# SSD scan: skip term and gate per head group on VectorE, and the first group norm taken inside the scan

## The chip, the cores and the metric

The kernel runs on one core of a Trainium2 chip. The metric is the device time of one execution in microseconds (us). Engines are named as the profile names them: PE is TensorE's matmul, PEld its weight load, DVE VectorE, ACT ScalarE, POOL GpSimd, SP the engine that issues most DMAs.

## What is computed

Two layers of a hybrid backbone run on 384 tokens (128 of context, 256 latent): an attention layer and a bidirectional Mamba-2 (SSD) layer, each followed by a mixture of experts. The change lies in the second half of the SSD layer alone, which is, cut to what matters:

```python
y_f, s_f = ssd_chunk_scan(xs, dt[:, :, 0], a[0], bmat, cmat, s0_f)
y_b, s_b = ssd_chunk_scan(flip(xs), flip(dt[:, :, 1]), a[1], flip(bmat), flip(cmat), s0_b)
y = y_f + flip(y_b) + xs * p['d'][:, None]                     # skip term
y = y.reshape(bsz, n, SSD_DI) * silu(z)                        # gate
y = rmsnorm(y.reshape(bsz, n, SSD_G, SSD_DI // SSD_G))         # 4 norm groups of 512 features
y = y.reshape(bsz, n, SSD_DI) * p['norm_g']
return y @ p['w_out'], ...
```

There are 32 heads of 64 features (2048 features, 16 chunks of 128 partitions), 4 norm groups, and 3 token tiles of 128.

## The kernel before

**The scan.** Features lie on partitions, tokens run along the free axis; `xf` holds the 16 chunks x 384 tokens of the convolved x, and y is written over it. The scan goes over 8 head groups `hg` of 4 heads (2 chunks each), and in each over 3 token tiles `t`; `n = 3*hg + t`. Every engine has its own list of work in a fixed order, written out by hand, with semaphores between the engines. PSUM banks are given out ahead of time by `plan_jobs` (L171): the scan's jobs go round 4 banks, the gate's projections `z` have two of their own.

Per head group, PE runs `outputs(hg, t)` (L2766) for the three tiles, called y_0, y_1 and y_2 below, and between them parts of work for the next group: `gate_steps` (the z projection, 16 steps of 3 matmuls per group), `turned(hg+1)` (transposes of x, and once per two head groups of B, with the C-B product) and `states(hg+1)`. Each `outputs` first multiplies a diagonal matrix `dskip` with `xf` (`skip`, L2772, line of the matmul L2776), which opens the accumulation, and adds the scan's terms to it (L2803). A matmul of fp32 operands stands in the trace as two.

For each `n` the decay matrix goes through several engines. SP fetches `rowb` (L723); DVE takes a minimum into `seg` (`clamped`, L2147, line L2155); ACT takes the exponential of `seg` (8 pieces, L1423) and of `rowb` (L1429); POOL multiplies `rowb` with C (L909); DVE multiplies `seg` with the masked C-B product (L2188); PE uses the result in `outputs`. DVE's list per `n` is: mask `seg` (L2188), once per two groups the masked C-B product (L2128, L2129), `gated` for the tile before (L2096, line L2106), `clamped(n+2)`; at t=0 also the next state and one half of the gate (L2164), at t=2 the low parts of the next z weights (`z_low`, L2171) and the other half of the gate. ACT's list at t=1 ends with the copies of the transposed x (`turned_out`, L1380), the two `dskip` diagonals of the next group (`skip_weights`, L1393, line L1398) and a quarter of the z weights' high part; then comes the exponential of t=2.

The head groups are alike but for one thing: the odd ones (1, 3, 5) hold the extra work on B and C for the two groups after them.

**After the scan.** When every y is gated (`y_ready`), ACT squares the chunks of norm group 0 and PE sums them over partitions (`group_sum`, L2831 for group 0, L2834 for the others, where DVE has added the four chunks first, L2214). ACT takes the inverse root (L970, L973), DVE multiplies (L2221), ACT and POOL split the result in a high and a low part (L1475, L924), and PE multiplies with the output weights (`out_chunks`; three matmuls per chunk and output job, L2249 to L2251). Three output jobs (so0 to so2) run interleaved over the 16 chunks; the other five follow one by one, and the weights of the fourth, sow3, can be split (ACT L942, DVE L2231) only when so0 is finished, since they take its weights' place. PE's order of this part is

```python
group_sum(0)
group_sum(1)
...
for g in range(SSD_G):
    out_chunks(range(SPL), g)
    if g + 2 < SSD_G:
        group_sum(g + 2)
```

## Time and profile before

| | |
|---|---|
| median of 3 runs | 1138.96 us (1138.81 to 1142.57) |
| the profiled execution | 1137.76 us, its span 1135.9 us |
| mean granted TensorE clock | 0.971 of full speed |
| busy, share of the span | PE 92%, PEld 73%, DVE 63%, ACT 57%, POOL 25% |
| the scan (first to last `outputs`) | about 694.5 to 837.8 us |
| the rest up to the last output matmul of the layer | up to 921.7 us |

All stretches are in us from the span's start. The span is the time between the first and the last instruction that the profiler recorded; some 1.9 us of the execution lie around it. Busy shares are averages over stages with different limits, so each stage has to be read by itself: which engine waits, and for whom. In the timeline each row is a start, a duration, engine, line, operation, tiles and shapes, a count of merged instructions, and in brackets the idle time of the engine before it and what ended that.

### The profile page before, as it was taken

How to read it: one execution, taken by the hardware profiler on the slowest of the kernel's cores; microseconds unless marked ns; L12 is line 12 of the kernel's file. 1: busy time of each engine (PE TensorE's matmuls, PEld its weight loads, DVE VectorE, ACT ScalarE, POOL GpSimd, SP SyncE). 2: the span in 40 equal slices, each digit the busy share in tenths (PEclk: the TensorE clock that was granted, in tenths of full speed). 3: DMA queues.
4: the chain of work that ended last, by engine and by line, in shares of the span. 5: the costliest groups of instructions: out<-in, count | busy, mean ns of one | idle time of the engine just before them, and what ended most of it. 6: DMA issues, size and time to landing. Idle time of an engine off the chain costs nothing.

```text
span 1135.9 us, 16858 instructions
## 1 busy us (share of the span) xinstructions
PE 1048.4 (92%) x5704; PEld 825.8 (73%) x5704; DVE 713.9 (63%) x1184; ACT 647.8 (57%) x1180; POOL 280.0 (25%) x235
## 2 busy tenths in 40 slices
PE   3899988999989999999699998999969989999997
PEld 1585654446947788887489997899859956788885
DVE  0553593434356899987555665778765125798994
ACT  2523543336254788886556447787865343688870
POOL 0440730002302000000616664344545601000000
PEclk9899999899998999999899999999989999999999
DMA  9554448994039999996513337565530306999963
GB/s 384 213 217 154 170 181 328 410 356 154 9 138 349 402 411 411 411 411 262 181 38 115 112 130 241 153 190 160 177 121 4 145 17 238 371 410 410 410 267 130
DMA packets 86367, 266.71 MB, mean 235 GB/s; under 512 B 7328, under 2 KB 39584, under 8 KB 73248
## 3 DMA queue, kind: packets, MB, share of 16 engines
q1 hardware_dynamic: 78496, 243.30, 56.6%
q0 software_dynamic: 2880, 12.58, 2.9%
q10 hardware_dynamic: 4928, 10.01, 2.4%
q8 instruction: 37, 0.61, 0.2%
q14 instruction: 26, 0.21, 0.1%
HBM read 245.68 MB, written 15.47 MB: 230 GB/s over the span
## 4 chain that ended last, share of the span: by engine, by line
PE 68%; DVE 9%; DMA 8%; ACT 6%; issue 4%; POOL 3%; ACTq 0%; SPq 0%; POOLq 0%; DVEq 0%
PE bank L2249 16%; PE bank L2250 15%; PE bank L2251 15%; PE bank L2273 3%; PE bank L2531 2%; PE bank L2803 2%; DMA new_kr<-kr 2%; POOL wlo L784 2%; DMA h_blk<-h_rows,tok_of 2%; DMA asq<-lam 2%; PE bank L2506 1%; PE bank L2295 1%; ACT whi L942 1%; ACT seg L1423 1%; DMA y_tok<-y_rows,slot_of 1%
## 5 line engine op out<-in xcount | busy, mean ns | idle before, releaser
L784 POOL TENSOR_TENSOR wlo<-raw,whi 128x512 fp32r<-128x512 f32 x112 | 150.4, 1377 | 233.5 <-ACT whi L942 227.6
L2249 PE MATMUL bank<-hhi,whi 128*128 128x384 f32 (+1 forms) x504 | 179.8, 357 | 12.2 <-DVE hlo L1558 10.1
L2250 PE MATMUL bank<-hlo,whi 128*128 128x384 f32 (+1 forms) x504 | 172.3, 342 | 0.0
L2251 PE MATMUL bank<-hhi,wlo 128*128 128x384 f32 (+1 forms) x504 | 171.9, 341 | 0.0
L1951 DVE TENSOR_TENSOR wlo<-raw_more,whi 128x1024 fp32r<-128x1024 f32 x108 | 128.9, 1221 | 18.9 <-ACT whi L1205 17.2
L1951 DVE TENSOR_TENSOR wlo<-raw,whi 128x1024 fp32r<-128x1024 f32 x108 | 128.1, 1218 | 8.3 <-ACT whi L1205 5.7
L1205 ACT CAST whi<-raw_more 128x1024 fp32r<-128x1024 f32 x108 | 111.4, 1049 | 34.6 <-PE bank L2251 29.5
L1205 ACT CAST whi<-raw 128x1024 fp32r<-128x1024 f32 x108 | 111.2, 1053 | 19.1 <-PE bank L2251 11.1
L2249 PE MATMUL bank<-whi,blk_hi 128*128 128x512 f32 x288 | 115.4, 401 | 1.9 <-DVE wlo L1951 1.9
L2250 PE MATMUL bank<-wlo,blk_hi 128*128 128x512 f32 x288 | 114.5, 397 | 0.0
L2251 PE MATMUL bank<-whi,blk_lo 128*128 128x512 f32 x288 | 114.4, 397 | 0.0
L2249 PEld LDWEIGHTS bank<-hhi,whi 128*128 128x128 f32 (+1 forms) x504 | 95.1, 189 | 26.4 <-issue 15.1
L2250 PEld LDWEIGHTS bank<-hlo,whi 128*128 128x128 f32 (+1 forms) x504 | 95.5, 190 | 0.8 <-issue 0.5
L2251 PEld LDWEIGHTS bank<-hhi,wlo 128*128 128x128 f32 (+1 forms) x504 | 95.4, 189 | 0.5
L813 POOL DMA_INDIRECT y_tok<-y_rows,slot_of x6 | 5.6, 937 | 338.6 <-POOLq L810 337.4
L1791 DVE SCALAR_TENSOR_TENSOR x<-bank,mod,x 128x128 f32<-128x128 f32 x96 | 34.4, 411 | 66.8 <-PE bank L2251 40.4
L942 ACT CAST whi<-raw 128x2048 fp32r<-128x2048 f32 x29 | 54.9, 1904 | 35.9 <-PE bank L2251 23.1
L2249 PEld LDWEIGHTS bank<-whi,blk_hi 128*128 128x128 f32 x288 | 54.5, 189 | 15.4 <-DVE wlo L1951 2.5
L2251 PEld LDWEIGHTS bank<-whi,blk_lo 128*128 128x128 f32 x288 | 54.5, 189 | 13.3
L2250 PEld LDWEIGHTS bank<-wlo,blk_hi 128*128 128x128 f32 x288 | 54.4, 189 | 12.9
L909 POOL TENSOR_TENSOR rowb<-rowb,bc 128x512 f32<-128x512 f32 x32 | 44.2, 1400 | 71.9 <-ACT rowb L1429 71.9
L2249 PE MATMUL bank<-whi,ht_hi 128*128 128x512 f32 x144 | 59.2, 411 | 1.1 <-DVE ht_lo L1963 1.1
(361 smaller groups left out, 2066.4 us busy)
## 6 DMA issues: line engine op xcount, KB each, us to landing
raw<-experts SPq DMA_DIRECT2D x108, 512.0 KB, 10.2
raw_more<-experts SPq DMA_DIRECT2D x108, 512.0 KB, 10.2
raw<-stream SPq DMA_DIRECT2D x50, 1024.0 KB, 5.0
modw<-wide_mods SPq DMA_DIRECT2D x34, 1024.0 KB, 9.0
rowb<-acs_rows SPq DMA_DIRECT2D x48, 256.0 KB, 4.9
raw<-zw SPq DMA_DIRECT2D x8, 1024.0 KB, 8.1
shared<-shared SPq DMA_DIRECT2D x6, 1024.0 KB, 5.8
h_next<-h_blk SPq DMA_DIRECT2D x9, 512.0 KB, 9.1
```

Source lines behind the costliest of these rows:

```text
L784: ins = pool.tensor_tensor(wlo[:, q % SPL, w], raw[:, pos % RAW, w], whi[:, q % SPL, w].bitcast(F32), ALU.subtract)
L909: pool.tensor_tensor(e4, e4, bc[:, 4 + hg // 2, t * P:(t + 1) * P].unsqueeze(1).to_broadcast([P, 4, P]), ALU.mult).then_inc(ce_ready, 1)
L942: act.copy(whi[:, q % SPL, :], raw[:, pos % RAW, :]).then_inc(hi_done, 1)
L1205: act.copy(unit(whi, j), raw_unit(j)).then_inc(ls.e_hi, 1)
L1791: ins = dve.scalar_tensor_tensor(x[:, kc, a:e], bk(job)[:, a:e], modcol(layer, section, kc, cls), x[:, kc, a:e], ALU.mult, ALU.add)
L1951: dve.tensor_tensor(unit(wlo, j), raw_unit(j), unit(whi, j).bitcast(F32), ALU.subtract).then_inc(ls.e_lo, 1)
L2249: pe.matmul(dst, whi_, xhi_, start=first, stop=False)
L2250: pe.matmul(dst, whi_, xlo_, start=False, stop=False)
L2251: return pe.matmul(dst, wlo_, xhi_, start=False, stop=last)
L2273: ins = pe.matmul(bank[MOD_BANK][32 * grp:32 * grp + 32, :], silc[:, m_, :], w[:, grp * 512:(grp + 1) * 512], start=m_ == 0, stop=m_ == KC ...
L2531: ins = pe.matmul(dst, w[:, c, kc, :], hn[:, kc, :], start=kc == 0, stop=kc == KC - 1)
L2803: ins = pe.matmul(dst[64 * p_:64 * p_ + 64, c * P:(c + 1) * P], lhs, rhs, start=False, stop=j >= len(terms) - 2, skip_group_check=True)
```

## The change

- The skip term leaves PE. `outputs` no longer multiplies `dskip` with `xf`; the first two scan terms open the accumulation instead. DVE adds the term when it takes y out of PSUM: `skipped` runs two operations of 128x128 (one per chunk, each with its own scalar) in place of the one of 128x256 in `gated`. ACT no longer makes the diagonals.
- The gate is applied once per head group, by one DVE operation of 128x768 after the third tile, with both inputs in SBUF. The factor 0.5 is dropped; the norm's epsilon becomes 4 times as large (`eps4`) in its place.
- The first norm group moves into the scan. POOL squares its four chunks in head groups 3 to 6 (`first_sq`), PE sums them between y_0 and y_1 of the last head group, ACT loads the table for the logarithm and takes the inverse root there, and DVE normalizes the four chunks (`normed(0)`) before it masks the last tile.
- After the scan, `group_sum(g+1)` stands in the middle of `out_chunks(g)` in place of ahead of it by one group. Only the last two chunks are sorted by output job, where the last four were.
- The load of the weights for so1 is issued one tile earlier, and buffers and PSUM banks of the last jobs are placed otherwise.

```diff
@@ plan_jobs
-        add([f"y{hg}_0"] + (turned(hg + 1) if more else []) + [f"y{hg}_1"] + ([f"z{2 * hg + 2}"] if more else []) +
+        add([f"y{hg}_0"] + (turned(hg + 1) if more else ["N_y0"]) + [f"y{hg}_1"] + ([f"z{2 * hg + 2}"] if more else []) +
...
@@ sync
-                if t == 2 and hg + 3 < Z_PIECES + 2:
+                if t == 2 and hg + 3 < Z_PIECES + 1:
                     load_z(hg + 3)
+                if n == TILES * (2 * SSD_G - 2) + 1:
+                    load_z(Z_PIECES + 1)
@@ gpsimd, at the end of each head group
+                if 3 <= hg < 7:
+                    c = hg - 3
+                    pool.wait_ge(gated_ready, c // 2 + 1)
+                    pool.tensor_tensor(first_sq[c][:, :], xf[:, c, :], xf[:, c, :], ALU.mult).then_inc(ysq_ready, 1)
@@ scalar
-                    act.activation(dskip[hg % 2 * 2 + c][:, :], k("ident"), ACT.Copy,
-                                   scale=v("ssd_d", 2 * hg + c, 1)).then_inc(dskip_ready, 1)
...
+                        if hg == 2 * SSD_G - 1:
+                            exp_and_log()
                     if t == 1:
                         if hg + 1 < 2 * SSD_G:
                             turned_out(hg + 1)
-                            skip_weights(hg + 1)
+                        else:
+                            inverse_root(yrs[:, 0, :], JOB["N_y0"], NTOK, 512, "eps4")
                         z_high(hg + 2, 0)
...
+                        if hg == 2 * SSD_G - 1:
+                            finished(act, JOB[f"st{hg}_1"])
+                            gated_high(0)
+                            gated_high(1)
+                            group_squares(1)
@@ vector
-                ins = dve.scalar_tensor_tensor(xf[:, both, ts], bk(n)[:, 0:2 * P].rearrange("p (c l) -> p c l", c=2),
-                                               0.5, z[:, gates, ts], ALU.mult, ALU.mult)
+                for c in range(2):
+                    xt = xf[:, 2 * hg + c, ts]
+                    ins = dve.scalar_tensor_tensor(xt, xt, v("ssd_d", 2 * hg + c, 1), bk(n)[:, c * P:(c + 1) * P],
+                                                   ALU.mult, ALU.add)
                 took(ins, n)
...
+                if t == TILES - 1:
+                    for c in (2 * hg, 2 * hg + 1):
+                        taken(dve, JOB[f"z{c}"])
+                    both, slots = slice(2 * hg, 2 * hg + 2), slice(2 * hg % 4, 2 * hg % 4 + 2)
+                    dve.tensor_tensor(xf[:, both, :], xf[:, both, :], z[:, slots, :], ALU.mult).then_inc(gated_ready, 1)
...
+                if n == TILES * 2 * SSD_G - 2:
+                    normed(0)
@@ tensor
-                skip(0)
                 pe.wait_ge(seg_masked, 2 * n + 2)
...
-                    if c:
-                        skip(1)
...
-                                        start=False, stop=j >= len(terms) - 2, skip_group_check=True)
+                                        start=j < 2, stop=j >= len(terms) - 2, skip_group_check=True)
...
                     turned(hg + 1)
+                else:
+                    group_sum(0)
...
-                if g == SSD_G - 1:
+                if g == SSD_G - 1 and c1 == 4:
                     steps.sort(key=lambda step_: step_[1])
...
-            group_sum(0)
-            group_sum(1)
...
-            for g in range(SSD_G):
-                out_chunks(range(SPL), g)
-                if g + 2 < SSD_G:
-                    group_sum(g + 2)
+            out_chunks(range(SPL), 0, 0, 2)
+            group_sum(1)
+            out_chunks(range(SPL), 0, 2, 4)
+            for g in range(1, SSD_G):
+                out_chunks(range(SPL), g, 0, 2)
+                if g + 1 < SSD_G:
+                    group_sum(g + 1)
+                out_chunks(range(SPL), g, 2, 4)
```

DVE where head group 5 goes over into 6, before: from the release of tile 1 of group 5 to the masking of tile 1 of group 6 (`bank` is PSUM, `s_135` and `s1a` are scan states).

```order
L2106 SCALAR_TENSOR_TENSOR xf<-bank,z 128x2x128
L2155 TENSOR_TENSOR seg_121<-rowb,bank 128x512 x2
L2171 TENSOR_TENSOR wlo<-raw,whi 128x512 x2
L2164 SCALAR_TENSOR_TENSOR z<-z,bank 128x384
L2171 TENSOR_TENSOR wlo<-raw,whi 128x512 x2
L2188 TENSOR_TENSOR seg_120<-seg_120,bank 128x512 x2
L2106 SCALAR_TENSOR_TENSOR xf<-bank,z 128x2x128
L2155 TENSOR_TENSOR seg_122<-rowb,bank 128x512 x2
```

The same place after the change (L2114 is `skipped`, L2123 the gate, L2168 `clamped`, L2184 `z_low`, L2177 half the gate's function, L2210 the mask):

```order
L2114 SCALAR_TENSOR_TENSOR xf<-xf,vec,bank 128x128 x2
L2168 TENSOR_TENSOR seg_120<-rowb,bank 128x512 x2
L2184 TENSOR_TENSOR wlo<-raw,whi 128x512 x2
L2177 SCALAR_TENSOR_TENSOR z<-z,bank 128x384
L2184 TENSOR_TENSOR wlo<-raw,whi 128x512 x2
L2210 TENSOR_TENSOR seg_119<-seg_119,bank 128x512 x2
L2114 SCALAR_TENSOR_TENSOR xf<-xf,vec,bank 128x128 x2
L2123 TENSOR_TENSOR xf<-xf,z 128x768
L2168 TENSOR_TENSOR seg_121<-rowb,bank 128x512 x2
```

Each release of a tile has one more operation, and the gate of the whole head group stands ahead of `clamped`, the next state and the mask of tile 1.

ACT at the last head group, before: from the exponential of tile 1 to the first squares.

```order
L1423 ACTIVATE seg_121<-seg_121,dts 128x128 x8
L1429 ACTIVATE rowb<-rowb 128x512 x2
L1360 CAST whi<-raw 128x512
L1423 ACTIVATE seg_122<-seg_122,dts 128x128 x8
L1360 CAST whi<-raw 128x512 x3
L964 ACT_TABLE_LOAD
L1463 ACTIVATE ysq<-xf 128x384 x4
```

The same place after the change (`yrs` is the inverse root, L1419 the high part of a normalized chunk, L1415 the squares of norm group 1):

```order
L972 ACT_TABLE_LOAD
L1436 ACTIVATE seg_120<-seg_120,dts 128x128 x8
L1442 ACTIVATE rowb<-rowb 128x512 x2
L978 ACTIVATE yrs<-bank,kon 128x384
L981 ACTIVATE yrs<-yrs 128x384
L1368 CAST whi<-raw 128x512
L1436 ACTIVATE seg_121<-seg_121,dts 128x128 x8
L1368 CAST whi<-raw 128x512 x3
L1419 CAST yhi<-xf 128x384 x2
L1415 ACTIVATE ysq<-xf 128x384 x4
```

The table load and the inverse root now stand ahead of the exponentials of tiles 1 and 2 of the last head group.

DVE at the last head group, after the change, from the mask of tile 1 to the first sums of squares (L2197 is `normed`):

```order
L2210 TENSOR_TENSOR seg_120<-seg_120,bank 128x512 x2
L2114 SCALAR_TENSOR_TENSOR xf<-xf,vec,bank 128x128 x2
L2197 SCALAR_TENSOR_TENSOR xf<-xf,vec,yrs 128x384 x4
L2210 TENSOR_TENSOR seg_121<-seg_121,bank 128x512 x2
...
L2184 TENSOR_TENSOR wlo<-raw,whi 128x512 x4
...
L2123 TENSOR_TENSOR xf<-xf,z 128x768
L2238 TENSOR_TENSOR ysq<-ysq 128x384 x3
```

Before, nothing stood between the release of tile 0 and the mask of tile 2.

## Rows read from the trace of the kernel before

**Rows 1.** Windows: stretch, its us, then each engine's busy us (instructions), PEclk, DMA.

```profile
690.00:838.00 148.00, 139.53 (x1311) 127.32 (x1309) 116.39 (x201) 115.59 (x316) 67.67 (x68) 0.98 0.57 173
...
880.00:900.00 20.00, 20.00 (x116) 20.00 (x115) 0.93 (x3) 6.43 (x5) 15.78 (x14) 1.00 0.54 208
```

**Rows 2.** Timeline of PE: `outputs` of head groups 3 and 4, start of 5.

```profile
754.46 0.61 PE L2803 MATMUL bank<-seg,xtok 128*64 128x128 f32 x8
754.90 0.39 PE L2776 MATMUL bank<-xf,dskip 128*64 128x128 f32 x4
755.12 0.61 PE L2803 MATMUL bank<-seg,xtok 128*64 128x128 f32 x8
...
766.33 0.44 PE L2776 MATMUL bank<-xf,dskip 128*64 128x128 f32 x4 [0.41 <-DVE bank L2129]
...
773.50 0.61 PE L2803 MATMUL bank<-seg,xtok 128*64 128x128 f32 x8
...
778.46 0.61 PE L2803 MATMUL bank<-seg,xtok 128*64 128x128 f32 x8
...
791.05 0.61 PE L2803 MATMUL bank<-seg,xtok 128*64 128x128 f32 x8
```

**Rows 3.** Timeline of DVE from head group 3 into 4.

```profile
772.12 1.27 DVE L2188 TENSOR_TENSOR seg<-seg,bank 128x512 f32<-128x512 f32 x2
...
777.08 1.28 DVE L2188 TENSOR_TENSOR seg<-seg,bank 128x512 f32<-128x512 f32 x2
```

**Rows 4.** Groups of DVE by form: count, busy us and mean ns, idle before.

```profile
L1951 DVE TENSOR_TENSOR wlo<-raw_more,whi 128x1024 fp32r<-128x1024 f32 x108 | 128.9, 1221 | 18.9 <-ACT whi L1205 17.2
L2188 DVE TENSOR_TENSOR seg<-seg,bank 128x512 f32<-128x512 f32 x48 | 31.8, 682 | 24.7 <-ACT seg L1423 24.7
L2106 DVE SCALAR_TENSOR_TENSOR xf<-bank,z 128x256 f32<-128x256 f32 x24 | 10.0, 417 | 0.1
L1791 DVE SCALAR_TENSOR_TENSOR x<-bank,mod,x 128x128 f32<-128x128 f32 x24 | 8.3, 346 | 26.2 <-PE bank L2251 14.9 <-PE bank L2656 8.3 <-PE bank L2664 3.0
```

**Rows 5.** Timeline of ACT at tile 1 of head group 3.

```profile
760.86 0.70 ACT L1398 ACTIVATE dskip<-kon,vec 128x128 f32<-128x128 f32 x2
```

**Rows 6.** Timelines of POOL and DVE where they run at the same time.

```profile
769.82 3.53 POOL L909 TENSOR_TENSOR rowb<-rowb,bc 128x512 f32<-128x512 f32 x2 [6.44 <-ACT rowb L1429]
805.88 3.00 POOL L909 TENSOR_TENSOR rowb<-rowb,bc 128x512 f32<-128x512 f32 x2 [4.66 <-ACT rowb L1429]
806.43 3.00 DVE L2171 TENSOR_TENSOR wlo<-raw,whi 128x512 fp32r<-128x512 f32 x2
```

**Rows 7.** Timeline of PE: a wait; windows of the stretch right behind it.

```profile
247.48 0.63 PE L2286 MATMUL bank<-kon,modrow 128*128 128x128 f32 x4 [1.44 <-ACT modrow L958]
248.50:251.70 3.20, 3.20 (x14) 1.07 (x16) 1.35 (x3) 1.84 (x4) 0.00 (x0) 0.50 0.69 271
```

**Rows 8.** Timeline of ACT: a table load, and what follows it at once.

```profile
687.09 1.28 ACT L1409 ACT_TABLE_LOAD   x1
688.38 0.49 ACT L1368 ACTIVATE z<-bank 128x384 f32<-128x384 f32 x1
```

**Rows 9.** Timelines of the engines in the last head group and after it.

```profile
832.40 2.46 ACT L1423 ACTIVATE seg<-seg,dts 128x128 f32<-128x128 f32 x8
843.77 2.21 DVE L2221 SCALAR_TENSOR_TENSOR xf<-xf,vec,yrs 128x384 f32<-128x384 f32 x4 [4.78 <-ACT yrs L973]
849.12 1.62 PE L2834 MATMUL bank<-ysq,kon 128*128 128x384 f32 x2 [6.56 <-DVE ysq L2214]
850.78 0.58 ACT L970 ACTIVATE yrs<-bank,kon 128x384 f32<-128x384 f32 x1 [3.75 <-PE bank L2834]
854.05 4.98 POOL L924 TENSOR_TENSOR ylo<-xf,yhi 128x384 fp32r<-128x384 f32 x4 [3.27 <-ACT yhi L1475]
874.74 1.91 ACT L942 CAST whi<-raw 128x2048 fp32r<-128x2048 f32 x1 [3.78 <-PE bank L2251]
879.03 0.19 PEld L2249 LDWEIGHTS bank<-yhi,whi 128*128 128x128 f32 x1 [0.47 <-DVE wlo L2231]
```

More of the change, by code:

```diff
@@ L228, in plan_jobs @@
     for n in range(at):
-        b = gates.get(n, turn % (CORE_BANKS if n in core else SCAN_BANKS if n in scan else JOB_BANKS))
+        b = fixed.get(n, turn % (CORE_BANKS if n in core else SCAN_BANKS if n in scan else JOB_BANKS))
         where.append((b, uses[b]))
         uses[b] += 1
-        if n not in gates:
+        if n == job["N_y3"] or n not in fixed:
             turn = b + 1
@@ L1405, in third_high, with group_squares, gated_high @@
                 act.copy(whi[:, X_SPL, quarter(i)], third_raw[:, quarter(i)]).then_inc(third_hi, 1)
+            def group_squares(g):
+                act.wait_ge(gated_ready, 2 * (g + 1))
+                if g == 1:
+                    finished(act, JOB["z15"])
+                if g >= 2:
+                    finished(act, JOB[f"N_y{g - 2}"])
+                for c in range(4 * g, 4 * g + 4):
+                    act.activation(ysq[:, c % 8, :], xf[:, c, :], ACT.Square).then_inc(ysq_ready, 1)
+            def gated_high(c):
+                act.wait_ge(yn_ready, c + 1)
+                act.copy(yhi[:, c, :], xf[:, c, :]).then_inc(yhi_ready, 1)
             bias3 = dts[:, 7, :].rearrange("p (t d) -> p t d", t=TILES)
-            skip_weights(0)
             act.add_instruction(mybir.InstLoadActFuncSet(name=nc.get_next_instruction_name(),
@@ L1454, in _ @@
             act.sem_inc(hi_done, SPL)
-            exp_and_log()
-            act.wait_ge(y_ready, 2 * SSD_G * TILES)
-            def group_squares(g):
-                if g >= 2:
-                    finished(act, JOB[f"N_y{g - 2}"])
-                for c in range(4 * g, 4 * g + 4):
-                    act.activation(ysq[:, c % 8, :], xf[:, c, :], ACT.Square).then_inc(ysq_ready, 1)
-            group_squares(0)
-            for g in range(SSD_G):
+            finished(act, JOB[f"y{2 * SSD_G - 1}_2"])
+            gated_high(2)
+            gated_high(3)
+            for g in range(1, SSD_G):
                 if g >= 2:
                     act.wait_ge(yn_ready, 4 * (g - 1))
-                inverse_root(yrs[:, g % 2, :], JOB[f"N_y{g}"], NTOK, 512)
+                inverse_root(yrs[:, g % 2, :], JOB[f"N_y{g}"], NTOK, 512, "eps4")
                 if g + 1 < SSD_G:
@@ L2177, in _, with normed @@
             clamped(1)
+            def normed(g):
+                taken(dve, JOB[f"N_y{g}"])
+                r = yrs[:, g % 2, :]
+                for c in range(4 * g, 4 * g + 4):
+                    dve.scalar_tensor_tensor(xf[:, c, :], xf[:, c, :], v("ssd_g", c, 1), r, ALU.mult,
+                                             ALU.mult).then_inc(yn_ready, 1)
             gate(0)
@@ L2770, in outputs @@
                 taken(pe, JOB[f"xt{hg}_1"])
-                pe.wait_ge(dskip_ready, 2 * hg + 2)
-                def skip(c):
-                    for p_ in range(2):
-                        cols = slice(64 * p_, 64 * p_ + 64)
-                        pe.matmul(dst[cols, c * P:(c + 1) * P], dskip[hg % 2 * 2 + c][:, cols],
-                                  xf[:, 2 * hg + c, t * P:(t + 1) * P], start=True, stop=False, skip_group_check=True)
-                skip(0)
                 pe.wait_ge(seg_masked, 2 * n + 2)
@@ L2810, in _, with group_sum @@
             states(0)
+            def group_sum(g):
+                dst = opened(JOB[f"N_y{g}"])[:, 0:NTOK]
+                if g == 0:
+                    for c in range(4):
+                        pe.wait_ge(ysq_ready, c + 1)
+                        ins = pe.matmul(dst, ones, first_sq[c][:, :], start=c == 0, stop=c == 3)
+                else:
+                    pe.wait_ge(ysq_added, 3 * g)
+                    ins = pe.matmul(dst, ones, ysq[:, 4 * g % 8, :], start=True, stop=True)
+                ins.then_inc(jobs_done, 1)
             for hg in range(2 * SSD_G):
@@ L2816, in _ @@
                     turned(hg + 1)
+                else:
+                    group_sum(0)
                 outputs(hg, 1)
@@ L2825, in _ @@
                     gate_steps(2 * hg + 3, 6, KC)
-            def group_sum(g):
-                dst = opened(JOB[f"N_y{g}"])[:, 0:NTOK]
-                if g == 0:
-                    for c in range(4):
-                        pe.wait_ge(ysq_ready, c + 1)
-                        ins = pe.matmul(dst, ones, ysq[:, c, :], start=c == 0, stop=c == 3)
-                else:
-                    pe.wait_ge(ysq_added, 3 * g)
-                    ins = pe.matmul(dst, ones, ysq[:, 4 * g % 8, :], start=True, stop=True)
-                ins.then_inc(jobs_done, 1)
             def out_parts(i):
@@ L2840, in out_parts, with out_chunks @@
                 return wh, wl
-            def out_chunks(jobs, g):
-                steps = [(kc, i) for kc in range(4 * g, 4 * g + 4) for i in jobs]
-                if g == SSD_G - 1:
+            def out_chunks(jobs, g, c0=0, c1=4):
+                steps = [(kc, i) for kc in range(4 * g + c0, 4 * g + c1) for i in jobs]
+                if g == SSD_G - 1 and c1 == 4:
                     steps.sort(key=lambda step_: step_[1])
```

60 lines of the change are left out of this document (25 added, 35 removed).

## The prediction

> **What bounds the kernel now.** I read the busy shares by stretch first, then the order of work inside one head group, then the end of the scan. Over the scan PE is busy for 139.5 of 148 us, DVE for 116.4 and ACT for 115.6 [rows 1]. PE is the bound, but two engines stand close behind, and the order in which they hand work to each other decides. From y_0 of head group 3 to y_0 of group 4 it takes 773.50 - 754.46 = 19.04 us, from there to group 5 791.05 - 773.50 = 17.55 us [rows 2]. In an odd group (19.04) PE waits 0.41 us for DVE before y_2 [rows 2], and at the start of the next group DVE ends the mask of tile 0 at 772.12 + 1.27 = 773.39, 0.11 us before PE uses it [rows 2, 3]. The mask of tile 1 ends at 777.08 + 1.28 = 778.36, again 0.10 us before PE uses it at 778.46 [rows 2, 3]. So at the start of an even group DVE has no slack: what DVE gets more of there, PE waits for. In an odd group DVE has a lead at y_0, gained in the even group before.
>
> **What the change takes from PE and ACT.** Each `outputs` loses two sets of four skip matmuls; one set takes 755.12 - 754.90 = 0.22 us of PE's stream [rows 2]. Eight groups x three tiles x two chunks make 48 sets and 48 x 0.22 = 10.6 us of PE's time, 1.3 us per head group. ACT loses two diagonals per group, 0.70 us with their overlap, about 0.6 us of its stream, and they lie directly ahead of the exponential of tile 2 [rows 5].
>
> **What it gives to DVE.** Two operations of 128x128 with a PSUM input and a scalar from memory cost 0.346 us each in the nearest form, starting some 0.26 us apart, 0.61 us for both, against 0.417 us for the one of 128x256 [rows 4]: 0.19 us more per tile. The gate of 128x768 does not occur in the trace; it lies between 128x512 (0.682 us) and 128x1024 (1.221 us, part of it waits) [rows 4]. Midway gives 0.95 us, some 0.87 us of DVE's stream. Per head group that is 3 x 0.19 + 0.87 = 1.44 us, 11.5 us over eight groups: more than PE loses.
>
> **Even groups (2, 4, 6).** Between the masks of tiles 0 and 1 DVE took 778.36 - 773.39 = 4.97 us. One release (0.19) and the gate (0.87) come in between: 6.03 us, so y_1 starts 6.1 us after y_0 where it started 4.96 us after. PE itself would need 4.96 - 2 x 0.22 = 4.52, so it waits 1.6 us. From y_1 to the next y_0 PE was the bound (791.05 - 778.46 = 12.59 us) and saves four sets, 0.9 us. An even group takes 6.1 + 11.7 = 17.8 us: **0.2 us more**, three times. With the gate at the price of 128x512 it is 0.1 us less, at that of 128x1024 0.5 us more.
>
> **Odd groups (3, 5).** Here the path runs from y_0 over the transposes, ACT's copies and exponential, the mask of tile 2, the C-B product, the low parts of the z weights to the mask of tile 0 of the next group. It loses 0.22 us on PE and 0.6 on ACT, and gains 0.19 on DVE. But the low parts then collide with POOL. In group 3 DVE's second pair began just as POOL's multiplication of `rowb` did (769.82) and the mask followed at 772.12, 2.3 us later; in group 5 POOL began 0.55 us ahead of the pair, which then ended at 806.43 + 3.00 = 809.43, 3.55 us after POOL's start [rows 3, 6]. POOL's start hangs on ACT and does not move against the mask of tile 2, while DVE's pair begins 0.19 us later. So group 3 falls into the state of group 5: + 1.2 us, in which the 0.19 is contained, together **+ 0.4**. Group 5 is in that state already and gets the - 0.8 in full.
>
> **Groups 0 and 1.** Group 0 is free of DVE and gains 0.8 us by the two savings on PE and ACT; group 1 then has DVE with no lead, its second transposes wait for the PSUM bank of y_0, and it gives back 0.6. I take - 0.2 for both. The scan by these terms: - 0.2 + 3 x 0.2 + 0.4 - 0.8 = 0. **PE's 10.6 us turn into waits.**
>
> **TensorE's clock.** New waits are not free. After a wait of 1.44 us the granted clock was 0.50, that is 1.2 GHz in place of 2.4, over 248.50 to 251.70 [rows 7]; 3.2 us at half speed cost up to 1.6 us where PE is the bound. The change makes six waits of 1.4 to 2 us in the scan (the start of groups 2, 4 and 6, and their y_1). Some will fall short of a drop, some of the loss falls into the next wait: between 0 and 6 x 1.6 = 9.6 us, and I take **+ 2**.
>
> **The end.** Before, the first output matmul came right behind `group_sum(1)`, whose two matmuls ran from 849.12 to 850.74 [rows 9]. Tile 2's exponential in the last head group began at 832.40 and ended at 834.86 [rows 9]. Now a table load lies ahead of it, 1.28 us, the next activation 0.01 us behind it [rows 8], and the inverse root, two activations of which the first takes 0.58 us [rows 9], 1.1 us together. So the root is ready near 834.3 and tile 2's exponential ends near 837.2. But DVE first normalizes four chunks, 2.21 us [rows 9], with both inputs in SBUF, while POOL multiplies `rowb`: I let POOL hold it up twice, by the 1.2 us found above. It is done near 838.9, the mask of tile 2 near 839.7, its release 0.8 us later, and four low parts of weights (two such operations take 1.27 us [rows 3]), partly held up, near 843.7. The first output matmul comes near 843.8, some 6 us earlier. Then it loses again, in three ways.
> - The sum of group 1 stands behind two chunks and waits for DVE's last release, gate and three additions, which end near 848.5.
> - Each further group's sum now has two chunks as cover, where it had four: 18 matmuls at 20/116 = 0.17 us [rows 1], 3.1 us. From a sum's end at 850.74 to the end of the first low part at 854.05 + 1.25 it takes 4.6 us [rows 9]. So PE waits 1.4 us at groups 1 and 2 each, little at group 3, which squares nothing more.
> - so0 is now finished 12 matmuls, 2.1 us, before so2, where it was 24, 4.1 us. The weights of sow3 need 879.03 - 874.74 = 4.3 us on ACT and DVE after it, and PE waited 0.47 us for them [rows 9]; now 2.3 us.
>
> By this sum so2 ends at 875.1 and sow3 begins at 877.4, where it began at 879.03 [rows 9]: - 1.7. For the clock behind these waits I add 1.2: **- 0.5**. What follows, the last five output jobs and the second mixture of experts, is not touched and moves with it.
>
> By the Trainium skill, ScalarE: Activation LUTs, What ACT_TABLE_LOAD costs, a change of table takes some 1.28 us for the load and as much again for a drain, 2.66 us in all. Going by that, the estimate for the end would be 1.4 us later. The trace disagrees: 1.28 us, and the next activation follows at once [rows 8].
>
> **Edits costed at nothing.** POOL's four squares, some 1 to 1.3 us each, lie in its waits for ACT; without that cover they would delay `rowb`. The earlier load of so1's weights only helps, and the other PSUM banks of the last jobs are free by then.
>
> **Sum.** 0 + 2 - 0.5 = + 1.5 us. The profiled execution took 1137.76 us, 1.86 of them around its span; it would become 1139.3. The median of the runs shown lies 1.2 us higher, so I predict **1140.5 us**. A measurement of this kernel can tell about 0.5%, 5.7 us, from no change.
>
> **Rivals.**
> 1. *DVE's additions are hidden and PE stays the bound.* Then the scan gains its 10.6 us, and with the end's 0.5 it is 1138.96 - 11.1 = 1127.9 us. For it: DVE has 31.6 us of the scan idle [rows 1]. Against it: the idle time lies ahead of tile 2, where ACT is late (24.7 us in all [rows 4]), not ahead of tiles 0 and 1. A half of it would be 1133. Chance of 0.5% or more: 0.16.
> 2. *The clock drops after every new wait.* Place: y_0 and y_1 of groups 2, 4 and 6 and the three waits behind the scan. Price: nine times 1.6 = 14.4, against a sum of - 1.7 without the clock: 1151.7 us. It decides from about five drops on (8 - 1.7 = 6 us). For it: a wait of 1.44 us has done it [rows 7]. Against it: two of the waits in a pair lie close, and what PE loses ahead of a wait is absorbed there. Chance 0.22.
> 3. *The first norm does not start the output earlier*, since y_2 of the last head group waits behind it on DVE and ACT; the new covers are short all the same. Then the end costs 6 us more than in my sum, 1146.5; I count it half to the forecast, half to the slower side.
> 4. *The change doesn't do what it says.* The order of the instructions shows that it does; no chance.
>
> The forecast, within 0.5%, gets 0.62. The range leaves out some 1 in 10 on either side: at the low end most of rival 1 beyond a half of its gain, 1132; at the high end rival 2 beyond two thirds, 1149.
>
> **What would show it.** PE waits of about 1.5 us before y_1 of even groups and before y_0 of groups 2, 4 and 6, both for DVE's mask; 17.8 us from y_0 of group 4 to y_0 of group 5, 19.4 from group 3 to 4; the first output matmul some 6 us nearer to the start of the last head group; waits of 1.4 us for POOL's low parts at chunks 4 and 8; a wait of over 2 us before sow3. If PE shows no waits at the masks, the DVE step is wrong and rival 1 holds; if the clock is low in many stretches of the scan, rival 2.

## The result, and the profile after

The changed kernel takes 1137.07 us (median of 12 runs) where the kernel before took 1139.86 us (12 runs on the same chip); the ratio is 0.9973, with a 95% interval of 0.9962 to 0.9985. It is about 3 us **faster**. Forecast was 1.5 us more, 1140.5 us from the 1138.96 that was shown; the range of 1132 to 1149 holds the time, but the sign is wrong, by more than the measurement is uncertain.

The windows of the scan, from its first matmul to the end of the last z projection (z15), before and after the change (columns as in [rows 1]: PE, PEld, DVE, ACT, POOL):

```profile
698.69:828.09 129.40, 127.74 (x1187) 117.11 (x1189) 101.26 (x175) 99.34 (x271) 58.65 (x59) 0.99 0.58 173
696.00:826.68 130.68, 119.48 (x1023) 108.78 (x1025) 113.66 (x202) 96.09 (x257) 61.80 (x63) 0.98 0.57 174
```

PE lost 8.3 us of work and 164 matmuls, DVE gained 12.4 us, and the stretch is no shorter: PE's work has become waits. Timeline of PE at the first outputs of head groups 2, 3, 4 and 5, and of DVE at the mask of tile 1 of group 2:

```profile
734.59 1.09 PE L2813 MATMUL bank<-seg,xtok 128*64 128x128 f32 x16 [1.89 <-DVE seg L2210]
739.18 1.28 DVE L2210 TENSOR_TENSOR seg<-seg,bank 128x512 f32<-128x512 f32 x2
740.66 0.66 PE L2813 MATMUL bank<-seg,xtok 128*64 128x128 f32 x8 [1.48 <-issue]
...
752.39 1.09 PE L2813 MATMUL bank<-seg,xtok 128*64 128x128 f32 x16
...
771.85 1.09 PE L2813 MATMUL bank<-seg,xtok 128*64 128x128 f32 x16 [1.81 <-DVE seg L2210]
777.97 0.66 PE L2813 MATMUL bank<-seg,xtok 128*64 128x128 f32 x8 [1.53 <-issue]
...
789.69 1.09 PE L2813 MATMUL bank<-seg,xtok 128*64 128x128 f32 x16
```

The bracket at a row's end is the idle time ahead of it. The waits stand where they were expected, ahead of y_0 and y_1 of the even groups: 1.48 and 1.53 us ahead of y_1 (about 1.5 expected), 1.89 and 1.81 us ahead of y_0, a little more. Ahead of y_1 the trace names no releaser; DVE's mask ends at 739.18 + 1.28 = 740.46, 0.2 us before PE begins. Group 3 takes 771.85 - 752.39 = 19.46 us (19.4 forecast), group 4 789.69 - 771.85 = 17.84 us (17.8 forecast).

The end of the scan on PE, to be read against [rows 9]: the last tile, the first output matmul, the sum of norm group 1, chunks 4, 8 and 12, the fourth output job:

```profile
838.49 1.12 PE L2813 MATMUL bank<-seg,xtok 128*64 128x128 f32 x8 [4.63 <-DVE seg L2210]
...
842.28 0.69 PE L2270 MATMUL bank<-yhi,whi 128*128 128x384 f32 x1
...
847.38 0.88 PE L2829 MATMUL bank<-ysq,kon 128*128 128x384 f32 x2 [1.07 <-DVE ysq L2238]
...
853.06 0.45 PE L2270 MATMUL bank<-yhi,whi 128*128 128x384 f32 x1 [1.62 <-POOL ylo L932]
...
862.00 0.44 PE L2270 MATMUL bank<-yhi,whi 128*128 128x384 f32 x1 [1.68 <-POOL ylo L932]
...
869.93 0.45 PE L2270 MATMUL bank<-yhi,whi 128*128 128x384 f32 x1 [0.68 <-POOL ylo L932]
...
878.81 0.45 PE L2270 MATMUL bank<-yhi,whi 128*128 128x384 f32 x1 [2.26 <-DVE wlo L2252]
```

Nearly all of this is what the forecast describes, and none of it makes the kernel faster. I therefore cut each profiled execution into stretches by PE's first and last matmuls (us; "rest" runs from the last output matmul to the end of the span):

| | scan starts | scan, to the end of z15 | z15 to first output | outputs | rest |
|---|---|---|---|---|---|
| before | 698.69 | 129.40 | 21.88 | 71.73 | 214.20 |
| after | 696.00 | 130.67 | 15.61 | 79.19 | 211.43 |

The three stretches that the change rewrites took 223.01 us and now take 225.47. The gain lies ahead of them (2.7 us) and behind them (2.8 us), in code that the diff does not show. Is either real? That is what the experiments ask first.

### The profile page after: what moved, and what is told of

It reads as the page before. It is cut to its first block, busy times and chain, and to the rows that moved or that the text cites. A ratio compares the mean times of both kernels' runs of the same rounds, so it can differ in the third digit from the quotient of the medians.

```text
span 1132.9 us, 16495 instructions
## 1 busy us (share of the span) xinstructions
PE 1030.0 (91%) x5512; PEld 810.3 (72%) x5512; DVE 733.2 (65%) x1216; ACT 642.5 (57%) x1160; POOL 283.1 (25%) x239
## 4 chain that ended last, share of the span: by engine, by line
PE 64%; DVE 12%; DMA 9%; ACT 7%; issue 5%; POOL 3%; ACTq 0%; SPq 0%; POOLq 0%; DVEq 0%
PE bank L2270 15%; PE bank L2272 15%; PE bank L2271 15%; PE bank L2294 3%; PE bank L2552 2%; DMA new_kr<-kr 2%; DVE wlo L2184 2%; POOL wlo L788 2%; DMA h_blk<-h_rows,tok_of 2%; PE bank L2813 2%; DMA asq<-lam 2%; PE bank L2527 1%; ACT whi L950 1%; ACT seg L1436 1%; PE bank L2316 1%
```

## The experiments

Eleven kernels were run, in three sets, each set on one chip beside the kernel before. Their stretches, in the order in which they are spoken of:

| | ratio to before (95%) | scan starts | scan | z15 to first output | outputs | rest |
|---|---|---|---|---|---|---|
| e1, after again | 0.998 (0.9964 to 0.9996) | 695.75 | 130.66 | 15.62 | 79.18 | 211.49 |
| e3, before, wider table | 1.0004 (0.9987 to 1.002) | 696.41 | 130.50 | 21.79 | 72.24 | 215.86 |
| e2, skip half alone | 1.0026 (1.0009 to 1.0043) | 696.36 | 131.84 | 25.33 | 71.66 | 213.61 |
| e4, after, gate late | 0.997 (0.9953 to 0.9987) | 701.00 | 127.65 | 16.12 | 80.91 | 211.62 |
| e5, before, new banks | 0.9977 (0.9959 to 0.9994) | 698.25 | 130.35 | 21.78 | 72.20 | 211.42 |
| e6, after, old banks | 1.0002 (0.9985 to 1.002) | 696.98 | 129.08 | 15.62 | 79.20 | 214.32 |
| e7, e4 with quarters | 0.9939 (0.9917 to 0.9962) | 695.73 | 127.30 | 16.12 | 76.88 | 210.37 |
| e8, norm behind mask | 1.002 (1.0003 to 1.0036) | 698.71 | 130.27 | 17.65 | 79.86 | 211.51 |
| e9, e5 with quarters | 0.9979 (0.9963 to 0.9995) | 699.52 | 130.33 | 21.79 | 71.77 | 211.39 |
| e10, norm half alone | 0.9986 (0.9968 to 1.0004) | 696.54 | 128.80 | 15.69 | 79.62 | 212.05 |
| e11, e10 with quarters | 0.9958 (0.9944 to 0.9972) | 696.59 | 129.85 | 15.46 | 75.51 | 212.69 |

### Is the difference outside the change real? e1 and e3

e1 is the changed kernel once more, without an edit.

> The changed kernel as it is, once more: a second profiled execution and a second set of times. Theory A (the gain lies outside the changed stretch and is the same in every execution): again about -3 us against the kernel before, and the stretch from the first matmul of the scan to the last output matmul again 2 to 3 us longer than before (223.0 us there), with the part ahead of the scan some 3 us shorter (before: 698.7 us to the scan) and the second mixture of experts some 3 us shorter (before: 214.2). Theory B (executions differ by 2 to 3 us in the parts that wait for DMA, and the profiled execution of the changed kernel, 1134.7 us, was a lucky one): the median again about -3 us, but the part ahead of the scan is up to 3 us longer in this profile than in the first, while the changed stretch differs by less than 0.5 us between the two.

The ratio is 0.998. Its profile repeats the scan, the outputs and the rest within 0.1 us, and the part ahead within 0.3. e3 adds to the kernel before the one column of the table, and nothing else:

```diff
-("rank16", 16), ("rank4", 4)]
+("rank16", 16), ("rank4", 4), ("eps4", 1)]
```

> The kernel before with one column more in its table of constants (4 x epsilon, which nothing reads): the changed kernel carries it too, and with it every later input lies elsewhere in memory. If the gain outside the changed stretch comes from where the inputs lie: about -3 us, with the part ahead of the scan near 695.5 us in place of 698.7. If not: same as before within 1 us; its profile then is one more sample of how far the untouched parts vary from one execution to the next.

It is the same as before (1.0004), so where the inputs lie in memory gives nothing. The start of its scan is 2.3 us earlier than in the other profile of the same work, and over all thirteen profiles that start lies anywhere from 695.73 to 701.00. **The part ahead of the scan varies by 5 us from execution to execution**, so the 2.7 us found there say nothing. The rest is another matter: 214.20 and 215.86 in the two kernels of before, 211.43 and 211.49 in the two of after. That does not look like chance: theory B holds for the part ahead of the scan, theory A for the rest.

### What is different behind the scan? e5 and e6

In the second mixture of experts PE has a wait before the change that it does not have after it. Before the change, first PE's timeline with DVE's row for the shared expert's last product, then the windows row of the stretch behind (PEclk is the third number from the end):

```profile
962.55 6.64 PE L2531 MATMUL bank<-hn,shared 128*128 128x384 f32 x16
...
969.30 0.55 DVE L1933 TENSOR_TENSOR p<-sg,bank 128x384 f32<-128x384 f32 x1 [1.84 <-PE bank L2531]
...
971.06 0.49 PE L2249 MATMUL bank<-whi,blk_hi 128*128 128x512 f32 x1 [1.87 <-DVE wlo L1951]
```

```profile
972.00:975.30 3.30, 3.30 (x10) 2.53 (x9) 1.21 (x3) 1.04 (x1) 0.00 (x0) 0.50 1.02 395
```

After the change, the same place:

```profile
963.04 7.02 PE L2552 MATMUL bank<-hn,shared 128*128 128x384 f32 x16
969.61 0.69 PE L2270 MATMUL bank<-whi,blk_hi 128*128 128x512 f32 x1
...
970.17 0.55 DVE L1944 TENSOR_TENSOR p<-sg,bank 128x384 f32<-128x384 f32 x1 [2.22 <-PE bank L2552]
```

The first matmul of the first expert comes 1.87 us behind the shared expert's last before the change, and ahead of DVE's multiplication `p` after it. The reason stands in lines of PE's program that the change does not touch: the experts' first products go into a fixed bank (`U_BANK` is 0), and PE waits for DVE if the last product of the shared expert happens to lie there.

```
def up_taken(b):
    if BANK_OF[last_up][0] == b:
        taken(pe, last_up)
up_taken(U_BANK)
```

`plan_jobs` deals the banks out in rotation, `turn = b + 1`. The change gives N_y1 to N_y3 fixed banks and puts N_y0 into the scan, so every later job stands three banks on: the shared expert's fourth product (`shu1_3`) was in bank 0 and is in bank 3. e5 makes this shift alone, in the kernel before, for all the jobs from the second mixture of experts on:

```diff
         if n not in gates:
             turn = b + 1
+        if n == job["so7"]:
+            turn = 0
```

> The kernel before, with nothing changed but the PSUM banks of the jobs from the second mixture of experts on: they rotate on from bank 0 in place of bank 3, as they do after the change. So the fourth product of the shared expert lies in bank 3 in place of bank 0, and bank 0 is the one into which the first expert's products go. Theory C (half of the gain is this bank): PE's wait for DVE of 1.9 us before the first expert's first matmul is gone, and the low clock behind it too (972.0 to 975.4); the part behind the last output matmul takes 211.5 us in place of 214.2 to 215.9, and the kernel about 3 us less than before (0.9974). Rival (the second mixture of experts is shorter for another reason, or varies by itself): same as before within 1 us, the part behind the last output matmul still 213.5 to 216.

e6 takes it back in the changed kernel:

```diff
-            turn = b + 1
+            turn = 3 if n == job["so7"] else b + 1
```

> The changed kernel with the banks from the second mixture of experts on as they were before the change (from bank 3, the shared expert's fourth product in bank 0). Theory C: PE waits 1.9 us again before the first expert's first matmul, the part behind the last output matmul takes 214 to 216 us in place of 211.5, and the gain of the change is gone: 3 us slower than the changed kernel, the same as the kernel before within 1.5 us. Rival: still 2 to 3 us faster than the kernel before.

Both came as theory C had it. e5 is faster than before (0.9977) and has the rest at 211.42; e6 is the same as before (1.0002) and has it at 214.32. PE's timelines at the first expert, e5 and then e6:

```profile
963.90 6.70 PE L2533 MATMUL bank<-hn,shared 128*128 128x384 f32 x16
970.14 0.69 PE L2251 MATMUL bank<-whi,blk_hi 128*128 128x512 f32 x1
```

```profile
962.27 6.80 PE L2552 MATMUL bank<-hn,shared 128*128 128x384 f32 x16
970.96 0.49 PE L2270 MATMUL bank<-whi,blk_hi 128*128 128x512 f32 x1 [1.89 <-DVE wlo L1962]
```

Over the kernels with the old banks (before, e2, e3, e6) the rest takes 214.50 us in the mean, over the nine with the new ones (the rest of the table and the first profile of after) 211.55: **2.95 us**. Of these 1.87 are waiting; the low clock behind the wait, 3.3 us at half speed, is gone too and can account for the other 1.1. One thing stays open: DVE's `p` ends at 969.85 and PE's matmul begins 1.2 us later. The trace names as releaser a low part of weights that DVE begins at 969.77 and ends at 970.99. PE does not need it there: after the change and in e5 the same matmul begins (969.61, 970.14) before DVE begins that low part (970.64, 971.17). In PE's program the reading of the number of blocks and the start of a loop stand at this place; no run shows what they cost.

By the Trainium skill, PSUM — Partial Sum Buffer, PSUM bank collisions raise a hardware error, accesses to PSUM are to be guarded by bank and quadrant, or more simply by bank. This kernel guards them by bank, and the rows show the price where a planner moves two unrelated jobs into one bank.

### The two halves of the change. e2 and e10

e2 is the kernel before with the skip term and the gate per head group on DVE, and nothing of the norm's half:

```diff
-                skip(0)
...
-                gated((n - 1) // TILES, (n - 1) % TILES)
+                skipped((n - 1) // TILES, (n - 1) % TILES)
...
-            act.wait_ge(y_ready, 2 * SSD_G * TILES)
+            act.wait_ge(gated_ready, 2 * SSD_G)
```

> Only the first half of the change: VectorE adds the skip term and applies the gate per head group; the first norm stays behind the scan as before, and so do the order of the output chunks and the banks. My terms without the clock term: 0 for the scan, so 1.000 of before (within 1.5 us), with PE waiting about 1.5 us before y_1 of groups 2, 4 and 6. If the clock term of the prediction is real: +2 us. If the gain of the whole change comes out of PE's 48 sets of skip matmuls (rival 1): -3 us or more here already, and the norm's half of the change gives nothing.

It is 3 us slower (1.0026), where 0 was expected without the clock term and 2 with it. The scan is 1.3 to 2.4 us longer than in the two profiles of before shown above, and 3.5 us go behind z15. Timelines of DVE, ACT and PE at the end of e2's scan (release, gate, squares, sum):

```profile
839.14 0.60 DVE L2093 SCALAR_TENSOR_TENSOR xf<-xf,vec,bank 128x128 f32<-128x128 f32 x2
...
839.96 0.96 DVE L2102 TENSOR_TENSOR xf<-xf,z 128x768 f32<-128x768 f32 x1 [0.22 <-DVE xf L2093]
...
840.95 1.76 ACT L1453 ACTIVATE ysq<-xf 128x384 f32<-128x384 f32 x4 [3.03 <-DVE xf L2102]
...
841.62 4.51 PE L2812 MATMUL bank<-ysq,kon 128*128 128x384 f32 x8 [3.77 <-ACT ysq L1453]
```

The whole chain of the first norm begins behind the gate of the last head group, 840.95 - 839.14 = 1.81 us after the last release begins, where before only a release of 0.42 us [rows 4] lay ahead of it. And PE, which has waited 3.77 us, takes 4.51 us for the eight matmuls of the sum, at a granted clock of 0.50 from 842.4 to 845.6; in e5 it waited 1.46 us and took 2.82, at 1.00. So the skip half without the norm's half is a loss.

e10 is the other half alone, the changed kernel with the diagonals and the skip matmuls back and the gate per tile:

```diff
-                skipped((n - 1) // TILES, (n - 1) % TILES)
+                gated((n - 1) // TILES, (n - 1) % TILES)
...
+                skip(0)
                 pe.wait_ge(seg_masked, 2 * n + 2)
```

> The second half of the change alone: the changed kernel with the skip term back on PE (diagonals by ScalarE, one of the four in two halves for want of room) and the gate per tile on VectorE; the first norm stays in the scan, the output order and the banks as after the change. Between e2 (skip half alone, 228.8 us from the first scan matmul to the last output matmul) and the changed kernel (223.9 to 225.5) the norm's half gave 3 to 5 us. Theory F (it gives the same on top of the kernel before, 223.0 to 224.5): 220 us for that stretch, and with the banks' 3 us 1133 in all (0.994). Theory G (it only repairs what the skip half did to the end of the scan): the stretch stays at 223 to 225 and the kernel takes 1136 to 1137 (0.9975), no better than the changed kernel.

Theory G: the three stretches take 224.11 us, as before, and the kernel 1136.79 us (0.9986). The first norm within the scan gains nothing by itself: it brings the first output 6.1 us nearer to z15, and the outputs take 7.6 us longer than the 72.0 of the kernel before. Of these 1.5 are a fall of the clock: from the first matmul of the fourth output job to the last of the outputs e10 takes 44.19 us, with the clock at 0.50 over 876.8 to 880.0, and before, after, e1, e5 and e6 all take 42.66. So one profile's sum of stretches holds such chance too. Added to the skip half it repairs 3 to 5 us of that half's loss (228.83 in e2, 225.47, 225.46 and 223.90 in the three profiles with both halves).

### Waits that can be taken away. e4, e7, e9 and e11

e4 moves the gate from the release of tile 2 to behind the release of tile 0 of the next head group:

```diff
                     skipped((n - 1) // TILES, (n - 1) % TILES)
+                if n >= TILES and t == 1:
+                    gate_all(hg - 1)
```

> The changed kernel with the gate of a head group (128x768 on VectorE) moved from ahead of the mask of tile 1 of the next head group to behind it and behind the release of tile 0. If the waits before y_1 of groups 2, 4 and 6 (1.48 to 1.53 us) are what the gate's 0.9 us makes them, and PE is the bound from y_1 to the next y_0: they fall to about 0.6 us, and the kernel takes 2 to 3 us less than the changed one. If the delay only moves on (the gate then delays the mask of tile 2 and the low parts behind it): the wait turns up before y_2 or the next y_0, and the time stays within 1 us of the changed kernel's.

PE's timeline in e4 at y_1 of group 4 and at the fourth output job, then the windows row behind the latter:

```profile
780.81 0.66 PE L2818 MATMUL bank<-seg,xtok 128*64 128x128 f32 x8 [0.61 <-issue]
...
881.51 0.44 PE L2275 MATMUL bank<-yhi,whi 128*128 128x384 f32 x1 [2.26 <-DVE wlo L2257]
```

```profile
882.50:885.80 3.30, 3.30 (x13) 3.30 (x12) 0.91 (x3) 0.23 (x1) 3.30 (x4) 0.52 0.82 308
```

The wait fell to 0.61 as expected, and with it groups 4 and 6 from 17.8 us to 16.92 each, 0.9 us for each even group. The whole scan took 127.65 us, 3.0 less than in e1. In this profile 2.2 us were lost again: 0.5 ahead of the first output, and 1.5 of the 1.7 in the outputs behind the 2.26 us wait, where the clock fell (44.17 us from there to the last output, 42.66 without the fall). The times do not settle it: the medians differ by 2.8 us (1134.39 against 1137.16), the ratios (0.997 and 0.998) by 1.1, with intervals that overlap.

e7 goes on from e4 and splits the weights of the fourth output job by quarters, so that DVE starts behind ACT's first quarter and PE behind DVE's first:

```diff
-                act.copy(whi[:, q % SPL, :], raw[:, pos % RAW, :]).then_inc(hi_done, 1)
+                    for i in range(QUARTERS):
+                        w = quarter(i)
+                        act.copy(whi[:, q % SPL, w], raw[:, pos % RAW, w]).then_inc(third_hi, 1)
```

> The changed kernel with the gate behind tile 1 (as in e4) and the weights of the fourth output job split into high and low parts by quarters, so that VectorE begins behind ScalarE's first quarter and PE behind VectorE's first. If the 2.26 us wait of PE before the fourth output job is the chain of two whole copies, and what stands behind it is PE's own: the wait goes and the kernel takes 2 to 4 us less than e4 (the larger figure if the low clock behind that wait goes too), 0.993 to 0.995 of before. If the wait is only handed on, to the weights of the next output job or to the second mixture of experts: within 1 us of e4.

Timelines of ACT and DVE in e7 at this place:

```profile
871.60 2.19 ACT L953 CAST whi<-raw 128x512 fp32r<-128x512 f32 x4 [3.69 <-PE bank L2288]
872.32 2.50 DVE L2266 TENSOR_TENSOR wlo<-raw,whi 128x512 fp32r<-128x512 f32 x4 [4.96 <-ACT whi L953]
```

DVE begins 0.72 us behind ACT, PE shows no wait there any more, and its clock stays up. **e7 takes 1131.25 us (six runs), 0.9939 of before**: the best of all, some 4 to 5 us below the changed kernel (0.9973 and 0.998). e9 puts the quarters and e5's banks into the kernel before, without the change.

> The kernel before with nothing of the change in it, but with the two edits that the runs so far single out: the banks of e5 and the quarters of e7. The wait before the fourth output job was only 0.47 us in the kernel before [rows 9]. If e7's quarters gained by that wait alone: 0.5 us beyond e5, 1135.5 (0.997 of before). If quarters gain by something else as well (fewer whole copies in a row on ScalarE, the low clock behind): 2 us or more beyond e5. Against e7 (0.9939) it tells what the change with the late gate is worth by itself.

It takes 1136.09 us, no less than e5 (1135.95): the wait of 0.47 us there is one of PE's weight load, the quarters shorten the outputs by 0.4 us (72.20 to 71.77), and the times cannot show that. The change cut the cover of that wait from 24 matmuls to 12 and so made the room that the quarters then win back. e11 adds them to the norm's half alone.

> e10 with the quarters of e7. If the wait before the fourth output job stands in e10 as in the changed kernel (2.26 us): 2 to 3.5 us less than e10. Theory F: below e7 (1130 or less); theory G: 1133 to 1134, above e7.

1134.06 us, 2.7 less than e10, with the outputs at 75.51 us in place of 79.62 (1.5 of this is e10's fall of the clock); theory G's number. Against e7 it stands 0.5 us longer in the three stretches (220.82 to 220.30) and 2.8 us longer by the medians, with intervals that overlap (0.9944 to 0.9972, and 0.9917 to 0.9962); whether the skip half, with its gate put late, is worth anything in the end stays open.

### The first norm ahead of the last mask or behind it? e8

```diff
+                if n == TILES * 2 * SSD_G - 1:
+                    normed(0)
                 if n:
                     skipped((n - 1) // TILES, (n - 1) % TILES)
...
-                if n == TILES * 2 * SSD_G - 2:
-                    normed(0)
```

> The changed kernel with the normalization of the first norm group on VectorE behind the mask of the last tile in place of ahead of it. Theory D (the first output matmul sets the end of the scan): PE's wait of 4.6 us before y_2 of the last head group falls to about 0.6, the first output matmul comes 3 to 5 us earlier, and with it everything behind: 3 us or more less than the changed kernel. Theory E (VectorE's work up to the sum of norm group 1 sets the end, and the order in it does not matter): the first output matmul comes earlier, but PE then waits that much longer before the sum of group 1 or chunk 4; the same as the changed kernel within 1 us.

Both theories fell: it is slower than the kernel before (1.002). Timelines of DVE and PE in e8 (mask, first norm, low parts; the last tile, the first output):

```profile
837.05 0.69 DVE L2210 TENSOR_TENSOR seg<-seg,bank 128x512 f32<-128x512 f32 x1 [2.54 <-ACT seg L1436]
...
838.82 2.94 DVE L2197 SCALAR_TENSOR_TENSOR xf<-xf,vec,yrs 128x384 f32<-128x384 f32 x4
...
842.44 4.14 DVE L2184 TENSOR_TENSOR wlo<-raw,whi 128x512 fp32r<-128x512 f32 x4 [0.15 <-DVE xf L2114]
...
839.11 1.12 PE L2813 MATMUL bank<-seg,xtok 128*64 128x128 f32 x8 [2.95 <-DVE seg L2210]
...
846.63 0.69 PE L2270 MATMUL bank<-yhi,whi 128*128 128x384 f32 x1 [4.10 <-DVE wlo L2184]
```

DVE now idles 2.54 us for ACT's exponential ahead of the mask, the time in which the changed kernel does most of the first norm, and the low parts that the first output needs come that much later. Order on DVE does matter here, because the place ahead of the mask is one in which DVE would otherwise wait.

## Why the prediction was wrong

- **The step that failed: "What follows, the last five output jobs and the second mixture of experts, is not touched and moves with it", and the banks costed at nothing.** The new bank numbers were seen, but only asked whether the banks are free in time. The shift of the banks takes away a wait of 1.87 us and a stretch at the lower clock, 2.95 us in all (e5, e6). With the old banks the changed kernel is the same as before (1.0002, with an interval of about 2 us either way), so the measured gain is this one as far as these runs can tell.
- **The scan: 0 forecast, 0.0 found in the mean, but by parts that cancel.** Four profiles of the scan as it was (before, e3, e5, e9) take 130.15 us in the mean, the three with the change (after, e1, e6) 130.14. From y_0 of group 2 to y_0 of group 7, however, the four take 91.37 to 91.38 us and the three 92.02, 92.39 and 91.98: 0.6 us more, or 1.0 with e1's two falls of the clock, where the terms give 3 x 0.2 + 0.4 - 0.8 = 0.2. Groups 2, 3, 4 and 6 came within 0.1 us of their terms; the mis-sized one is group 5, which gains 0.5 us (19.62 to 19.12) and not 0.8. The first two groups came out 1.0 us shorter in the mean (37.94 against 38.97), where 0.2 shorter was forecast. The clock was at 0.50 there for 3 to 6 us in the four, for 4.2, 4.5 and 0 us in the three; no run shows whether the change or chance made that difference. DVE as the new bound and the places of the waits came as worked out. Rival 1 (PE stays the bound) is out. The gate's price was taken between two rows as 0.95 us; it is 0.96 us where POOL stands still and 1.06 to 1.79 us where POOL runs at the same time, here DVE and POOL in the changed kernel:

```profile
772.45 0.96 DVE L2123 TENSOR_TENSOR xf<-xf,z 128x768 f32<-128x768 f32 x1 [0.23 <-DVE xf L2114]
...
823.20 2.52 POOL L913 TENSOR_TENSOR rowb<-rowb,bc 128x512 f32<-128x512 f32 x2 [4.05 <-ACT rowb L1442]
824.75 1.79 DVE L2123 TENSOR_TENSOR xf<-xf,z 128x768 f32<-128x768 f32 x1 [0.23 <-DVE xf L2114]
```

By the Trainium skill, SBUF — State Buffer, Who interferes with whom, an instruction of VectorE with two inputs in SBUF contends with one of GpSimd that reads SBUF. The trace agrees: 1.79 against 0.96 us. The rows give the size as well: this gate ends at 826.54, 0.82 us behind the end of POOL's operation at 825.72. All 34 gates that began while POOL ran, in the seven traces that have this operation, ended 0.81 to 0.82 us behind the operation that POOL had under way; the 22 others took 0.96 us each.

- **The clock in the scan: + 2 forecast, 0 to 0.4 found.** The mechanism is there, most of its cost is not. In the first profile the clock stayed up behind all the new waits, in e1 it fell behind two of them. PE's timeline of e1 around the first, e1's windows behind both, and the window of the first profile of after at the first place:

```profile
733.95 1.53 PE L2813 MATMUL bank<-seg,xtok 128*64 128x128 f32 x16 [1.90 <-DVE seg L2210]
740.02 0.66 PE L2813 MATMUL bank<-seg,xtok 128*64 128x128 f32 x8
```

```profile
734.60:737.80 3.20, 3.20 (x16) 2.87 (x13) 3.10 (x6) 1.38 (x4) 0.35 (x1) 0.50 0.24 70
772.20:775.40 3.20, 3.20 (x16) 2.87 (x13) 3.10 (x6) 1.37 (x3) 0.44 (x1) 0.50 0.27 71
```

```profile
734.60:737.80 3.20, 3.20 (x28) 3.03 (x29) 2.97 (x7) 1.38 (x5) 0.00 (x0) 1.00 0.31 93
```

The first fence of the result has 1.48 and 1.53 us of waiting ahead of y_1 at these places; here there is none at 740.02. The slower matmuls ate the wait for the mask that came next: groups 2 and 4 take 17.80 us in e1, as without the drops. The odd groups behind them take 19.72 and 19.30 us, where 19.46 and 19.12 stand in the first profile: 0.2 to 0.3 us for a drop, where up to 1.6 was allowed for. Where PE waits for DVE anyhow, its slower clock cost little here; rival 2 named that absorption as evidence against itself and was still given 0.22.
- **The end: - 1.7 forecast without the clock, + 1.0 found.** The first output came 6.2 us nearer to z15 (6 forecast), the waits at chunks 4 and 8 are 1.62 and 1.68 (1.4), and the one before the fourth output job is 2.26 (2.3). So rival 3 (the first output does not come earlier) is out. But the outputs grew by 7.2 us, where 6 - 1.7 = 4.3 was forecast: PE waits 1.07 us for the sum of group 1, a wait that the prediction names but gives no size, and 0.68 at chunk 12, which was called little; 0.5 more went at chunks 4 and 8, and the two matmuls of that sum (0.88 us) now lie among the outputs. The + 1.2 for the clock behind these waits was not taken: the granted clock of the first profile of after is 1.00 over all of 844 to 928 us. In e4 and e10 it did fall there and cost 1.5 us, so the term is a chance and not a size.
- **The table load** costs what row [rows 8] said: ACT's rows of after are 1.28 us for the load and the next activation 0.02 us behind its end, nothing for a drain:

```profile
827.22 1.28 ACT L972 ACT_TABLE_LOAD   x1
828.52 0.69 ACT L1436 ACTIVATE seg<-seg,dts 128x128 f32<-128x128 f32 x2
```

- **The sum.** Without the clock, the scan and the end were forecast at 0 - 1.7 and measured at 0.0 + 1.0; with the clock's 3.2 the forecast for this place, + 1.5, came out near the measured + 1.0 by two errors that cancel, which is luck. From y_0 of group 2 to the last output alone, past the clock's chances at the start, the kernel before takes 184.8 to 185.2 us (before, e3, e5) and the changed one 186.9 (after, e6) and 187.3 (e1): the rewritten code is 1.7 to 2.5 us slower there. Adding - 2.95 to the + 1.0 gives - 2.0; the two sets of times say - 3.1 (0.9973) and - 2.3 (0.998), and the first one's interval reaches from - 1.7 to - 4.3. The time lies within 0.5% of no change, to which the forecast gave 0.62, and with the old banks it does too (1.0002): that chance was well placed, the sign and its cause were not.

## What to carry to other kernels

Where a planner deals out banks, slots or queues in rotation, a change in the number of jobs moves every later job: list what each late job shares its new place with before calling the code behind "untouched". A trace of before shows what there is to gain: every wait of PE behind the change whose releaser is the taking of a bank is one that a rotation can remove or add. Read the program beside it, for here the trace named a low part of weights as the releaser of that wait. And compare by stretches over several executions: the part ahead of the scan varied here by 5 us, more than the change was worth, and the first two head groups by the length of a low clock, while head groups 2 to 6 repeated within 0.1 us where the clock did.

## What the runs showed of the hardware that was not expected

A fall of the granted clock to 0.50 behind waits of 1.8 to 1.9 us comes in some executions and not in others of the same kernel: none behind 1.89 and 1.81 us in the first profile of after, two behind 1.90 us in e1. What it costs depends on what stands behind: 0.2 to 0.3 us in the scan, where the next wait took up most of it, and 1.5 us in the outputs of e4 and e10, where PE had no further wait.

A gate on DVE (128x768, both inputs in SBUF) that begins while POOL has an operation under way ends 0.81 to 0.82 us behind that operation, in 34 of 34 cases: it takes its time after that operation, not beside it.
